# First FFN's gate and up products in Strassen form for two of three subtiles, and LayerNorm sums over chunk pairs added on GpSimd

**Trace summary.** How to read it: one execution, slowest core, us unless ns; L and a number is a source line. 1 busy time by engine, 2 the same in 40 slices (tenths; PEclk the granted TensorE clock), 3 DMA queues, 4 the chain that set the end, 5 groups by cost and what they waited for, 6 DMA issues and landing times.

```text
span 4600.9 us, 60339 instructions; the slowest of 8 cores (4577.1 to 4600.9 us)
## 1 busy us (share of the span) xinstructions
PE 4378.5 (95%) x22468; PEld 2195.3 (48%) x22468; DVE 1730.2 (38%) x2858; ACT 1014.3 (22%) x1662; POOL 331.2 (7%) x313
## 2 busy tenths in 40 slices
PE   6999999999999999999889999998999999999986
PEld 4666666654554444444334444443444444444432
DVE  1121212165436434333263333343653453434336
ACT  0000000162015212021342121123410530202125
POOL 1000000000000000000000000000000000100000
PEclk9999999999999999999999999999999999999998
DMA  9765556444643858475796565574463555756662
GB/s 160 117 82 74 68 75 84 61 64 69 83 60 43 103 66 100 64 94 73 101 205 93 75 93 75 75 92 71 67 83 46 83 65 74 92 83 86 79 88 78
DMA packets 575564, 384.65 MB, mean 84 GB/s; under 512 B 5297, under 2 KB 562481, under 8 KB 575026
## 3 DMA queue, kind: packets, MB, share of 16 engines
q0 software_dynamic: 555728, 343.96, 56.9%
q1 hardware_dynamic: 19554, 36.82, 2.5%
HBM read 706.87 MB, written 17.83 MB: 158 GB/s over the span
## 4 chain that ended last, share of the span: by engine, by line
PE 86%; DMA 6%; DVE 4%; issue 2%; ACT 1%; DVEq 0%; another core or an unknown queue 0%; POOL 0%; ACTq 0%; POOLq 0%
PE ps L487 28%; PE ps L564 26%; PE ps L479 14%; PE ps L684 5%; PE ps L729 4%; PE ps L699 2%; PE ps L665 2%; PE ps L639 2%; DMA ring<-wu_a 1%; DMA ring<-wu_c 1%; DMA act<-xT 1%; DVE ps L1001 1%; PE ps L443 1%; DVE res L1014 1%; PE ps L447 1%
## 5 line engine op out<-in xcount | busy, mean ns | idle before, releaser
L564 PE MATMUL ps<-work,ring 128*128 128x512 bf16 (+1 forms) x6336 | 1257.0, 358 | 51.7 <-DMA ring<-wd_c 27.9
L564 PEld LDWEIGHTS ps<-work,ring 128*128 128x128 bf16 x6336 | 621.7, 98 | 662.9 <-issue 67.8
L487 PE MATMUL ps<-act,ring 128*128 128x512 bf16 x3840 | 869.9, 380 | 10.6 <-DMA ring<-wg_a 5.2
L479 PE MATMUL ps<-act,ring 128*128 128x342 bf16 (+1 forms) x4992 | 797.6, 322 | 65.1 <-DMA ring<-wg_a 35.8
L487 PE MATMUL ps<-work,ring 128*128 128x512 bf16 x2880 | 665.1, 380 | 10.3 <-ACT ps L824 10.3
L479 PEld LDWEIGHTS ps<-act,ring 128*128 128x128 bf16 x4992 | 486.6, 98 | 374.4 <-issue 84.6
L487 PEld LDWEIGHTS ps<-act,ring 128*128 128x128 bf16 x3840 | 375.6, 98 | 466.3 <-issue 15.5
L824 ACT ACTIVATE ps<-ps 128x512 f32<-128x512 f32 x360 | 209.7, 582 | 1438.0 <-PE ps L487 1424.3
L1117 DVE TENSOR_TENSOR res<-ps,res 128x512 f32<-128x512 f32 (+1 forms) x432 | 272.4, 632 | 606.4 <-PE ps L564 567.5
L487 PEld LDWEIGHTS ps<-work,ring 128*128 128x128 bf16 x2880 | 282.0, 98 | 354.6 <-issue 18.9
L1026 DVE SCALAR_TENSOR_TENSOR work<-work,ps 128x342 bf16<-128x342 f32 (+1 forms) x156 | 83.8, 537 | 622.0 <-PE ps L479 622.0
(11 more groups left out here) (97 smaller groups left out, 2664.5 us busy)
## 6 DMA issues: line engine op xcount, KB each, us to landing
ring<-wg_a POOLq DMA_DIRECT2D x44, 1024.0 KB, 12.3
ring<-wu_a POOLq DMA_DIRECT2D x44, 1024.0 KB, 10.6
ring<-wg_c POOLq DMA_DIRECT2D x44, 1024.0 KB, 12.1
ring<-wu_c POOLq DMA_DIRECT2D x44, 1024.0 KB, 10.2
ring<-w_in POOLq DMA_DIRECT2D x40, 1024.0 KB, 9.5
ring<-wd_a POOLq DMA_DIRECT2D x16, 1536.0 KB, 12.7
ring<-wd_c POOLq DMA_DIRECT2D x16, 1536.0 KB, 11.3
ring<-wd_a POOLq DMA_DIRECT2D x16, 1280.0 KB, 12.5
```

The lines of the kernel that those rows point to most:

```text
L479: i = pe.matmul(ps[:, 0:n], view[:, k, mm * 128:(mm + 1) * 128], self.act[:, k, c:c + n], start=(k == 0), stop=(k == KD - 1))
L487: i = self.nc.tensor.matmul(ps[:, 0:512], lhs(k), rhs(k), start=(fresh and k == 0), stop=(k == 7), skip_group_check=True)
L564: i = pe.matmul(ps[:, 0:n], view[:, k, c4 * 128:(c4 + 1) * 128], self.hid(P, w, k, c, n), start=(k == 0), stop=(k == kk - 1))
```

**Timings so far.**

| what | before |
|---|---|
| median of the runs | 4627.04 us (4603.75 to 4644.82) |
| span of the profiled execution, slowest core | 4600.9 us |
| PE busy | 4378.5 us (95%), 22468 matmuls |
| DVE busy | 1730.2 us (38%) |
| ACT busy | 1014.3 us (22%) |
| POOL busy | 331.2 us (7%) |
| chain that ended last | PE 86%, DMA 6%, DVE 4%, issue 2%, ACT 1% |
| ACT copy of a bank of 512 columns as seed (L824) | 582 ns |
| ACT silu of 342 columns (L808) | 478 ns with few of 512 among them |
| mean granted PE clock of the eight cores | 0.981 to 0.983 |

**Task.**

```python
h = layer_norm(ALPHA * h + 0.5 * swiglu(h, ffa_gate, ffa_up, ffa_down), ln_a_g, ln_a_b)   # stage a
z = h @ w_in + b_in                      # stage m: gated spatial unit and short convolution, both from z
...
h = layer_norm(ALPHA * h + (jnp.concatenate([y_a, y_b], axis=-1) @ w_out + b_out), ln_m_g, ln_m_b)
h = layer_norm(ALPHA * h + 0.5 * swiglu(h, ffc_gate, ffc_up, ffc_down), ln_c_g, ln_c_b)   # stage c
# swiglu(x) = (silu(x @ w_gate) * (x @ w_up)) @ w_down; D_MODEL 2048, D_FF 5632; x is (2, 8192, 2048) float32
```

**Change tried.** Stage a of pass 0 takes its pairs 2 to 21 through `pe_seven` for subtiles 0 and 1, at 342 columns, and multiplies subtile 2 the plain way afterwards (`pe_third`). There `S3` gets a place of its own in the ring, so that the raw weights survive for the third subtile; a panel takes 16 KiB of each partition's ring. The ring grows from 43,008 to 49,152 bytes a partition, and `dynamic_dma_scratch_size=8192` is passed to the program. POOL adds the copies and squares of two neighbouring chunks into one (`pool_pair`, written before and now switched on), and PE takes only the odd chunks' tiles. NRS, the slots for copies and squares, goes from 6 to 8, and LAG from 2 to 4. At the start of the later FFNs ACT evicts the first two gates ahead of the LayerNorm's head.

```diff
-RING = 3 * (RAW + EXT)
-NRS = 6
-LAG = 2
-PAIRS = False
+EXT3 = 4 * 8 * 128 * 2
+RING = 3 * (RAW + EXT3)
+SCRATCH = 8192
+NRS = 8
+LAG = 4
+PAIRS = True
...
-        nc = self.nc = bass.Bass("TRN2", target_bir_lowering=False)
+        nc = self.nc = bass.Bass("TRN2", target_bir_lowering=False, dynamic_dma_scratch_size=SCRATCH)
...
-                            ext = 0 if plain(P, w) or q < STD else EXT
+                            ext = 0 if q < STD else EXT3 if three(P, w) else EXT
...
+        if three(P, w):
+            self.pe_third(P, w, q, kind, raw)
+
+    def pe_third(self, P, w, q, kind, raw):
+
+        pe = self.nc.tensor
+        pn = self.panel_no[P, w, kind, q]
+        c, n = subs(P, w)[2]
+        for mm in range(2):
+            if kind == "g":
+                name = ("gate", P, w, q, 2, mm)
+                before = self.take_wide(name, self.s_act, "silu", P, w, q, 2, mm)
+            else:
+                name = ("up", P, w, q, 2, mm)
+                before = self.take_wide(name, self.s_dve, "hid", P, w, q, 2, mm)
+            if before:
+                pe.wait_ge(before[0], self.at(*before[1:]))
+            ps = self.ps[self.bank_of[name]]
+            for k in range(KD):
+                i = pe.matmul(ps[:, 0:n], raw[:, k, mm * 128:(mm + 1) * 128], self.act[:, k, c:c + n],
+                              start=(k == 0), stop=(k == KD - 1))
+            i.then_inc(self.s_acc, self.mark("acc", name, ("panel_used", pn)))
+
+    def s3(self, P, w, raw, sums):
+
+        return sums[:, 3] if three(P, w) else raw[:, 0:8, 128:256]
...
+                if q >= STD:
+                    self.pe_seven(P, w, q, "g")
+                    self.pe_seven(P, w, q, "u")
+                elif three(P, w) and q == 0:
...
         self.act_seed("A", "B", "cAB", key, "P1")
+        if three(P, w) and not gate:
+            for mm in range(2):
+                self.act_silu(P, w, q, 2, mm)
...
     def act_ffn(self, P, w, late):
...
         else:
+            for mm in range(2):
+                self.act_silu(P, w, 0, 0, mm)
             self.act_ln_head(*late)
...
-                        self.act_silu(P, w, q, si, mm)
+                        if (si, q) != (0, 0):
+                            self.act_silu(P, w, q, si, mm)
...
+    def dve_first_start(self):
+
+        P, w = 0, "a"
+        for si in range(3):
+            for mm in range(2):
+                self.dve_hid(P, w, 0, si, mm)
+        self.dve_k2()
+        for si in range(2):
+            self.nc.vector.wait_ge(self.s_x[P, si], 16)
+        for name in ("T1", "T2", "T4"):
+            self.dve_t(P, w, name, None)
+        self.dve_s(P, w, STD, "g")
+        for si in range(3):
+            for mm in range(2):
+                self.dve_hid(P, w, 1, si, mm)
+        self.dve_t(P, w, "T3", None)
```

More of the change, by code:

```diff
@@ L52 @@
     NCC += _n
-WORK = 67584
-HID0, SG0, SG_FIRST = 0, 24576, 12 * W * 2
-T0, M0 = 32768, 57344
+W3 = 3 * 342
+WORK = 67840
+HID0, SG0, SG_FIRST = 0, 24576, 12 * W3 * 2
+T0, M0 = 32768, 57600
+T0_FIRST = SG_FIRST + 6 * 342 * 4
 Y0, U0 = 0, 10 * TP * 2
@@ L60 @@
 NB0 = VG0 + 4 * 512 * 4
-RB0, K0 = 40960, 49152
+RB0, K0 = 40960, 49408
 H0 = U0
 ACC0 = H0 + 2 * W * 4
-assert SG_FIRST + 6 * 342 * 4 <= RB0 and SG0 + 8192 <= T0 and T0 + 3 * 8192 <= M0
+assert T0_FIRST + 3 * 8 * 342 * 2 <= K0 and SG_FIRST + 6 * 342 * 4 <= RB0 and SG0 + 8192 <= T0 and T0 + 3 * 8192 <= M0
 assert NB0 + 4 * 512 * 2 <= RB0 and ACC0 + 2 * TP * 4 <= RB0 and M0 + 5 * 2048 <= WORK
@@ L69, in subs, with three @@
     return THREE if (P, w) == (0, "a") else TWO
-def plain(P, w):
+def three(P, w):
     return (P, w) == (0, "a")
 def groups(P, w):
-    k = plain(P, w)
+    k = three(P, w)
     return tuple(zip(FIRST[k], GROUPS[k]))
 def group_of(P, w, q):
-    return max(i for i, f in enumerate(FIRST[plain(P, w)]) if f <= q)
+    return max(i for i, f in enumerate(FIRST[three(P, w)]) if f <= q)
 class Prog:
@@ L185, in sg @@
     def sg(self, P, w, si, mm, n):
-        if plain(P, w):
+        if three(P, w):
             return self.wf(SG_FIRST + 4 * n * (2 * si + mm), n)
@@ L197, in mt, with tsum @@
         return self.wf(M0 + 2048 * i, 512)
-    def tsum(self, i, k, nk=1):
-        o = T0 // 2 + (8 * i + k) * 512
-        v = self.work[:, o:o + 512 * nk]
+    def tsum(self, P, w, i, k, nk=1):
+        n = subs(P, w)[0][1]
+        o = (T0_FIRST if three(P, w) else T0) // 2 + (8 * i + k) * n
+        v = self.work[:, o:o + n * nk]
         return v.rearrange("p (k n) -> p k n", k=nk) if nk > 1 else v
@@ L239, in add_panel @@
         view = self.ring[:, lo // 2:mid // 2].rearrange("p (k n) -> p k n", k=kk)
-        sums = self.ring[:, mid // 2:hi // 2].rearrange("p (i k n) -> p i k n", i=3, k=8) if ext else None
+        sums = self.ring[:, mid // 2:hi // 2].rearrange("p (i k n) -> p i k n", i=ext // 2048, k=8) if ext else None
         self.panels.append(dict(key=key, src=src, view=view, sums=sums, lo=lo, hi=hi, last=True, before=before))
@@ L482, in pe_gate_up, with pe_eight @@
             self.pe_stat(2)
-    def pe_eight(self, ps, fresh, lhs, rhs):
+    def pe_eight(self, ps, n, fresh, lhs, rhs):
         for k in range(8):
-            i = self.nc.tensor.matmul(ps[:, 0:512], lhs(k), rhs(k), start=(fresh and k == 0), stop=(k == 7),
+            i = self.nc.tensor.matmul(ps[:, 0:n], lhs(k), rhs(k), start=(fresh and k == 0), stop=(k == 7),
                                       skip_group_check=True)
@@ L497, in pe_seven @@
         key = (P, w, q, kind)
-        c0, c1 = TWO[0][0], TWO[1][0]
+        (c0, n), (c1, _) = subs(P, w)[0:2]
+        s3 = self.s3(P, w, raw, sums)
         first = (q, kind) == (STD, "g")
@@ L518, in pe_seven @@
             pe.wait_ge(self.s_dve, self.at("T1", P, w, 6))
-        i = self.pe_eight(E, True, lambda k: sums[:, 0, k, :], lambda k: self.tsum(0, k))
+        i = self.pe_eight(E, n, True, lambda k: sums[:, 0, k, :], lambda k: self.tsum(P, w, 0, k))
         i.then_inc(self.s_acc, self.mark("acc", ("P5",) + key))
@@ L525, in pe_seven @@
             pe.wait_ge(self.s_dve, self.at("T2", P, w, 6))
-        i = self.pe_eight(B, False, lambda k: sums[:, 1, k, :], lambda k: self.tsum(1, k))
+        i = self.pe_eight(B, n, False, lambda k: sums[:, 1, k, :], lambda k: self.tsum(P, w, 1, k))
         i.then_inc(self.s_acc, self.mark("acc", ("P6",) + key))
-        i = self.pe_eight(A, False, lambda k: raw[:, 8 + k, 0:128], lambda k: self.act[:, 8 + k, c0:c0 + 512])
+        i = self.pe_eight(A, n, False, lambda k: raw[:, 8 + k, 0:128], lambda k: self.act[:, 8 + k, c0:c0 + n])
         i.then_inc(self.s_acc, self.mark("acc", ("P2",) + key))
@@ L535, in pe_seven @@
             pe.wait_ge(self.s_dve, self.at("T3", P, w, 6))
-        i = self.pe_eight(B, False, lambda k: raw[:, k, 128:256], lambda k: self.act[:, k, c1:c1 + 512])
+        i = self.pe_eight(B, n, False, lambda k: s3[:, k, :], lambda k: self.act[:, k, c1:c1 + n])
         i.then_inc(self.s_acc, self.mark("acc", ("P7",) + key))
         pe.wait_ge(self.s_dve, self.at("S4", *key))
-        i = self.pe_eight(C, False, lambda k: sums[:, 2, k, :], lambda k: self.act[:, 8 + k, c1:c1 + 512])
+        i = self.pe_eight(C, n, False, lambda k: sums[:, 2, k, :], lambda k: self.act[:, 8 + k, c1:c1 + n])
         i.then_inc(self.s_acc, self.mark("acc", ("P3",) + key))
@@ L545, in pe_seven @@
             pe.wait_ge(self.s_dve, self.at("T4", P, w, 6))
-        i = self.pe_eight(D, False, lambda k: raw[:, 8 + k, 128:256], lambda k: self.tsum(2, k))
+        i = self.pe_eight(D, n, False, lambda k: raw[:, 8 + k, 128:256], lambda k: self.tsum(P, w, 2, k))
         i.then_inc(self.s_acc, self.mark("acc", ("P4",) + key, ("panel_used", pn)))
+        if three(P, w):
+            self.pe_third(P, w, q, kind, raw)
[19 more added lines that the diff above has]
+        return sums[:, 3] if three(P, w) else raw[:, 0:8, 128:256]
     def pe_down(self, P, w, g, cg, si):
@@ L574, in pe_ffn @@
             for q in range(first, first + npair):
[L575 to L581, removed]
+                if q >= STD:
+                    self.pe_seven(P, w, q, "g")
+                    self.pe_seven(P, w, q, "u")
+                elif three(P, w) and q == 0:
+                    for si in range(ns):
+                        self.pe_gate_up(P, w, "g", q, si)
+                        self.pe_gate_up(P, w, "u", q, si)
+                    self.pe_rowsums()
+                elif three(P, w):
                     for si in range(ns):
@@ L610, in pe_rowsums @@
             self.freed[4 + i] = (self.s_dve, "k2", 4 * i + 3)
+        c, n = THREE[0]
+        for b in (6, 7):
+            pe.matmul(self.ps[b][:, 0:n], self.ones_m[:], self.act[:, 0, c:c + n], start=True, stop=True)
     def pe_mix(self, P, p, s):
@@ L812, in act_silu_of @@
         act = self.nc.scalar
-        act.activation(out=self.sg(P, w, si, mm, 512), in_=src, func=AF.Silu).then_inc(
+        n = subs(P, w)[si][1]
```

(63 more changed lines are left out.)

18 lines of the change are left out of this document (7 added, 11 removed).

**Forecast.** The prediction took TensorE, busy for 95% of the span, as the bound; -46 us (fewer products) - 41 (chunk pairs) - 40 (waits) + 20 (costs) gave -107 us, hence 4520 us, between 4460 and 4590 us.

**After the run.** The changed kernel took 4502.4 us (median of 4 runs, lowest 4480.12) against 4635.93 us. So the kernel is faster by 2.1 to 3.5%.

A forecast was written before the change was run, and what follows sets the result against it.

The forecast's parts named there:

- What bounds the kernel: Whole kernel: TensorE is the bound, busy for 95% of the span, so the number of products leaving its queue counts.
- The ring: Down-projection weights: room for four panels instead of three takes perhaps 15 us of the 27.9 and 23.8 us of waits.
- Seven products: First FFN, pairs 2 to 21: 88 instead of 96 matmuls per panel, 320 x 145 ns or 46 us saved.
- the seeds and banks: First FFN's shorter slots: ScalarE's seed must finish within 1.2 us and banks turn over faster, costing 10 us.
- the start: Sums and differences at the start: a cost of 5 us.
- Chunk pairs: Statistics' sums and squares: adding chunk pairs on GpSimd halves both streams on TensorE, saving 41 us.
- weights issued later behind the adds: GpSimd's queue: weight issues come later because of the adds, costing some 5 us.
- The adverse case: GpSimd's queue: adds of say 6 us hold statistics and weights; kernel near 4700 us; chance of over 1% slower 0.06.
- The wait for the statistics' copies: TensorE's 12.5 us wait at 512 columns: nearly all should go with four tiles of lag.
- The silus ahead of the LayerNorm: Stage starts: two silus issued earlier should remove most of TensorE's 14.4 us of waits for silus.

**Why the prediction was right in its total and wrong in its parts.**

The prediction was 4520 us, 107 us below the time before; measured were 4502.4 us, and beside the kernel before the change took off 2.8%, about 130 us. The total came out near because one large term that was priced too low stood against several that were priced too high.

- **What bounds the kernel.** PE was said to be the bound, so that a removed matmul counts in full where it never stops. That held: with only GpSimd's adds of chunk pairs switched off the changed kernel took 34 to 45 us more for 41 us of matmuls. (Where two figures are given, here and below, one is against the middle one of the changed kernel's three executions and the other against its profiled and fastest one, both on the median span of the cores.)
- **The ring: the term that was mis-sized, and the main cause of the outcome.** The prediction gave the larger ring 15 us of 51.7 us of waits, because it would hold four down-projection panels where three fitted. That reason was wrong where the waits stood: the four panels of a last group, 40,960 bytes, had fitted into 43,008 as well. Their place was the trouble. The small ring was set back to its start there, which put the first down-projection panel (in the first FFN of pass 0 the second) over the up panel that PE used last, so its load could only start once PE had finished that panel, and PE ran dry. With the ring (and the descriptor space) alone changed the kernel took 0.983 of the time, some 79 us less, about 60% of the whole gain; the descriptor space alone gave nothing that shows (4585.22 us against 4586.62 to 4593.49 us). The four waits, 51.7 us, fell to none. The prediction also left out that the granted clock was down behind each wait: 12 matmuls of 391 ns behind a wait of 13 us, about 1.4 us lost behind each of the other three, an estimated 7 us for the four places.
- **Seven products: 46 us foretold less 15 us of costs, 21 to 31 us measured.** With eight products put back in the first FFN alone, the kernel took 21 to 31 us more, and the next stage started 30.0 us later. The 320 matmuls are there. On the core whose windows were read the seven products lose some 20 us against the plain form: PE waited 6.4 us for ScalarE's seeds, 2.3 us for an eviction and 1.5 us for weights, its matmuls around these gaps were slower (146.2 ns against 144.9 ns, 6 us in all), and the first 150 us had 3.6 us more idle time. The prediction had put 10 us for the seeds and banks and 5 us for the start among its costs. Both are near what was measured; the slower matmuls it left out.
- **Chunk pairs: 41 us foretold, 34 to 45 us measured**, with the adds switched off in the changed kernel. Part of that may hang on the early silus, since PE's wait for VectorE at the stage starts rose from 33.0 to 46.4 us with the adds off. The 5 us foretold for weights issued later behind the adds can't be told from the scatter: that wait of the gates' later panels was 12.6 us on the slowest core with the adds and 7.9 us without, and 1.0 us on another core with them. The adverse case, an add of over 4.3 us, didn't come: one takes 2.13 us at 512 columns and 1.48 us at 342. The Trainium skill, GPSIMD Engine Reference, Elementwise — side-by-side cycle accounting, measures 4497 ns for an add of 2048 float32 elements, 2.2 ns each; the 1024 bfloat16 elements here take 2.08 ns each, which is close to it, for another data type.
- **The wait for the statistics' copies: "nearly all of it should go" was too much.** The sums waited 21.6 us for ScalarE before, at both widths, and still wait 13.1 us, now for GpSimd. With two tiles of lag in place of four, and the silus late, it was 50.6 us, and the kernel took 17 us more, or 24 us when each is held against the kernel before on its own chip.
- **The silus ahead of the LayerNorm: wrong sign.** The prediction counted most of 14.4 us saved by two silus ahead of the LayerNorm; with them put back behind it the median span of the changed kernel was 20 to 32 us shorter. The step that failed is to read a wait for a bank as if its releaser alone had to move: the seventh tile's bank was freed late in the same LayerNorm chain, so the wait moved from ScalarE to VectorE, and what had been 16.4 + 5.4 us was 33.0 us, with a second table load in that chain. That is some 11 to 13 us of the difference; the rest is not traced.

In order, on the median span of the profiled executions: ring -77 us, then pairs, lag and early silus together -22 us, then seven products -31 us; sum -130 us. On the middle ones of all executions compared it is -72, -19 and -21 us, -112 us in all. That the total came within 18 us of 4520 us is in part luck: the ring gave some 57 to 62 us more than its 15, and the early silus cost where they were to gain. What stays open is the exact share of the lag within the -22 us: it was only varied with pairs on and silus late.

**What to carry to other kernels.**

A wait of a whole load's length at the end of every FFN is a matter of placement: look at which panel the waiting load overwrites, and here 6 KiB of ring were worth 72 to 77 us, more than 320 matmuls of 145 ns. Price a long stop of TensorE at more than its length: here it cost 1.4 to 2.7 us more, because the granted clock stood at 0.50 to 0.70 in the 5 us behind it. And before an eviction is moved forward, follow the next banks too: if the chain that releases them is the same, the wait changes its name and can grow.

**What the runs showed of the hardware.**

After a stop of 13.5 us the granted clock stood at 0.50 for the first 5 us in which PE worked again, the lower level of 1.2 GHz, and a 512-column matmul took 391 ns instead of 215; after stops of 8.8, 15.0 and 14.4 us it stood at 0.67 to 0.70 on average over such 5 us. GpSimd adds 1024 bfloat16 elements a partition in 2.13 us, also while VectorE is busy (3.79 us of the 4.00 from 1370 us, in which one add took 2.12 us), and VectorE's own instructions did not get longer: the multiplication of its LayerNorm (L1058, L1017 before) has a mean of 687 ns in both kernels. Setting the space for DMA descriptors to 8192 bytes alone changed nothing that shows (4585.22 us against 4586.62 to 4593.49 us). A table load before the root lengthened the step from variance to reciprocal by its own 1.28 us, from 1.51 to 2.79 us.
